# Conv mixer of the first token tile moved beside the second half of the expert gather

## The chip, the cores and the metric

One core of one Trainium2 chip runs the whole program. The metric is the time of one execution on the device, in microseconds (us). TensorE is written PE, VectorE DVE, ScalarE ACT, GpSimd POOL, SyncE SP. SP and POOL issue DMA transfers.

## What is computed

One token sequence of 256 tokens with 1024 channels passes two blocks, all in float32.

- Block one: a hybrid mixer (short convolutions and a gated delta rule), cross attention to 256 memory tokens, and an expert layer. In the expert layer each token picks 8 x 16 = 128 of 16384 experts; `y = sum_e gate_e * gelu(x . u_e) * v_e`. Row e of the table holds `u_e` and `v_e`, 8 KB together. Then comes an RMS norm (`norm_final`).
- Block two, first layer, the convolution mixer (`h` is the normed and modulated input):

```
a, b, g = split(h @ w_in, 3)
y = a * sigmoid(b)
y = depthwise_conv(y, dw, 31 taps, 15 zeros on both sides) + db
y = silu(layernorm(y)) * silu(g)
x = x + gate * (y @ w_out)
```

- Block two, second layer: a pooling mixer with the same frame (`v, g = split(h @ w_in)`, window means, a grouped product, `w_out`).

## The kernel before

**Layout.** Activations lie with channels on the partitions: `hA`, `xn`, `yc` are 128 partitions x 8 blocks (KB) x 256 tokens. The tokens form two tiles of 128. Weights come in "units" of 128 x 4096 floats (2 MB), loaded by SP in the order of `LOADS`, each into the slot that `LOAD_SLOT` gives it; SP waits in order for each slot to be free.

**Stages.** `chain(0)` takes the first tile through mixer, attention and routing scores. `chain(1)` does it for the second tile, with the gather of the first tile's experts beside it. The gather goes on after `chain(1)`, and then the last stage does both tiles of block two.

**The gather.** It has 256 gathers (`GATHERS`) of 128 rows x 8 KB = 1 MB each, issued by POOL (L433) as soon as the entry of an 8-deep ring is free (`row_free`). Two gathers make a slot (`slot(s)`, 128 slots), 16 slots a group of 32 tokens (`q`, `p = divmod(s, 16)`). In slot s, DVE multiplies the two landed rows with the tokens and sums them (L1522), ACT applies Gelu (L1057), DVE builds two small scaled matrices (`diag`, L1540), and PE multiplies the value halves with them (L576) and frees the ring entries. In between DVE does routing steps of later groups (`ROUTE_STEPS`: four per slot in slots 56 to 63, two in 64 to 111). `repeated_tokens` (PE L541, ACT L1002) prepares the next group's tokens at p = 10 to 13. In the last group the norm of the first 224 tokens is done inside the slots (`h3_squares`, `h3_sums`, `h3_roots`, `h3_normed`, `h3_shift`), the last 32 tokens after it.

**Order on the engines.** Every engine's program is written out by hand, and each runs in order. SP reaches the first unit of the last stage, `cv_ab0`, after all units of `chain(1)`, and waits there until the last row has landed:

```
                if (t, u) == (2, "cv_ab0"):
                    sp.wait_ge(sem(f"row_in{RING - 1}"), 16 * (GATHERS // RING))
```

**The last stage.** PE does the value and gate products: `cv_ab0` to `cv_ab3` hold two channel blocks each, 128 columns of a and 128 of b. A "half" is 2 x 8 matmuls of 256 columns into one of four PSUM banks. `first_half` (L849) does the first of them in two tiles, since the last 32 tokens come late; `last_half` (L869) does the other 7, then three halves of g. ACT makes `sigmoid(b)` (L1311), DVE multiplies it with a into the padded `ypad` (`glu`, L1905), which frees the bank. DVE then runs the 31 taps of blocks 0 to 5 over 256 tokens and of block 6 over the first 128 (`conv_taps`, L1917 to L1925). PE convolves block 7 and the second tile of block 6 with diagonal matrices (L896) that ACT builds (L1330). When all blocks are in `yc`, PE sums them for the layer norm's mean (L908), and everything after it depends on that.

The functions that the diff touches:

Of the kernel before, what the change touches and what calls it, by code (L numbers as in the profile page):

```python
# [11 lines left out]
P = 128  # L12
D = 1024
# [24 lines left out]
for _name, _w in (("ones", P), ("eps", 1), ("one", 1), ("iota16", 16), ("ident", P), ("upto", P), ("whole", P),  # L38
# [28 lines left out]
PAIRS = [(t, f"{u}{h}") for t in range(TT) for u in CHAIN_UNITS[t] for h in (("a", "b") if u.startswith("mem") else ("",))]  # L67
PAIR_NO = {p: i for i, p in enumerate(PAIRS)}
# [81 lines left out]
def build(nc, x_t, mem_t, cols_d, c_d, const_d, small_d, keys_d, units_d, grp_d, mod_d, uv_d, out_d, dbg=None):  # L150
    with ExitStack() as ctx:
# [77 lines left out]
        w_pq1 = area(R, 4096).rearrange("p (k n) -> p k n", k=KB)  # L229
# [24 lines left out]
        all_scores = area(M4, 2048)  # L254
        x_rep = [area(M4 + 2048 + 1024 * i, 1024) for i in range(2)]
# [21 lines left out]
        hB = blocks(area(12288, 2048), KB)  # L277
        ypad = area(0, 8 * 286).rearrange("p (b t) -> p b t", b=KB)
        sgb = blocks(area(2304, 512), 2)
        odd_taps = area(2816, S)  # L280
        tap_diag = [area(a, CV_TAPS * P).rearrange("p (a c) -> p a c", a=CV_TAPS) for a in (M4, 14336)]
        yc, gT, ycn = (blocks(area(5120 + 2048 * i, 2048), KB) for i in range(3))
        vpad = area(14336, 8 * 272).rearrange("p (b t) -> p b t", b=KB)
        win = [area(16512 + 544 * i, 544).rearrange("p (b t) -> p b t", b=2) for i in range(4)]
        pooled = blocks(area(18944, 2048), KB)
        count_inv = area(20992, 1024)
        sq_all = blocks(area(M3, 2048), KB)
        h4_sums = blocks(area(M2, 512), 2)
        roots = area(M3 + 2048, 2 * S).rearrange("p (i n) -> p i n", i=2)
# [85 lines left out]
        def _(sp):  # L375
            sp.dma_start(hA[:, :, tokens(0)], x_t[:, :, tokens(0)]).then_inc(sem("x_in0"), 16)
            sp.dma_start(cols[:], cols_d).then_inc(sem("cols_in"), 16)
            for n, (t, u) in enumerate(LOADS):
                slot = LOAD_SLOT[n]
                before = [LOADS[i] for i in range(n) if LOAD_SLOT[i] == slot]  # L380
                if (t, u) == (2, "cv_ab0"):
                    sp.wait_ge(sem(f"row_in{RING - 1}"), 16 * (GATHERS // RING))
                if (t, u) == (2, "cv_ab2"):
                    sp.wait_ge(sem("chain_done"), TT)
                    sp.wait_ge(sem("row_free6"), GATHERS // RING)
                    sp.wait_ge(sem("row_free7"), GATHERS // RING)
# [7 lines left out]
                if u == "cv_g0":  # L394
# [6 lines left out]
                elif u == "grp":  # L401
                    sp.dma_start(wring[:, slot, 0:4, :].rearrange("p k n -> p (k n)"), grp_d).then_inc(sem(f"w_in{slot}"), 16)
# [10 lines left out]
            for i in range(4):  # L413
                need(sp, "result", 2 * (i + 1))
                sp.dma_start(out_d[:, 2 * i:2 * i + 2], hB[:, 2 * i:2 * i + 2]).then_inc(sem("stored"), 16)
# [22 lines left out]
        def _(pe):  # L438
# [115 lines left out]
            def h3_sums(i, half):  # L554

                if i == 0:
                    need(pe, "h3_squares", half + 1)
                    if half == 0:
                        aux_begin("h3.0")
                for k in range(4 * half, 4 * half + 4):  # L560
                    weight = gain2[:, k:k + 1].broadcast_to([P, P]) if i else ones
                    mm = pe.matmul(aux_ps[:, S * i:S * i + H3_N], lhsT=weight, rhs=sq_most[:, k, :], start=(k == 0), stop=(k == KB - 1))
                if i and half:
                    post(mm, "aux")

            def slot(s):
# [14 lines left out]
                if q == GROUPS - 1 and 7 <= p < 11:  # L581
                    h3_sums((p - 7) // 2, (p - 7) % 2)
# [250 lines left out]
            aux_begin("h3.1")  # L833
            post(pe.matmul(aux_ps[:, 0:2 * G], lhsT=ones, rhs=last_sums.rearrange("p i n -> p (i n)"), start=True, stop=True), "aux")

            def first_half():

                load = LOAD_NO[2, "cv_ab0"]
                w = wring[:, LOAD_SLOT[load]]
                pe.wait_ge(sem(f"w_in{LOAD_SLOT[load]}"), 16 * LOAD_COUNT[load])  # L840
                p = FIRST_LAST["cv_ab0"]
# [1283 lines left out]
```

## Time and profile before

| | |
|---|---|
| median of 3 runs | 1198.71 us (1197.43 to 1200.72) |
| profiled execution: its own time | 1200.98 us |
| its span, first to last instruction | 1199.2 us |
| PE busy | 881.1 us (73%) |
| DVE busy | 815.8 us (68%) |
| ACT busy | 256.3 us (21%) |
| DMA moved | 402.51 MB, mean 336 GB/s |
| mean granted PE clock | 0.805 of full |

The shares are means over stages that are limited by different things, so the profile is read stage by stage. Each float32 matmul leaves two records of PE (and two weight loads, PEld). [...]

### The profile page before, as it was taken

Reading aid. Unit: us, or ns where it says so; the run is one execution under the profiler, and the core shown is the slowest. Engines: PE = TensorE matmul, PEld = TensorE weight load, DVE = VectorE, ACT = ScalarE, POOL = GpSimd, SP = SyncE. Lnnn points to the kernel's source line nnn. Section 1 sums busy time; section 2 is a strip of 40 time slices with the busy share of each in tenths; the row PEclk is TensorE's granted clock in tenths of the full one; section 3 lists DMA queues with packets and bytes.
Section 4 is the critical chain, followed back from the end, with each engine's and each line's share of the span. In section 5 each row is a group of like instructions: output and inputs, shape, how many; then the busy total and the mean of one; then the engine's idle time right before and its main releaser. Section 6 shows DMA issues by size and latency. Waiting matters only on the chain. (4 is left out here: it accounts for less than half of the span.)

```text
span 1199.2 us, 17385 instructions
## 1 busy us (share of the span) xinstructions
PE 881.1 (73%) x6808; PEld 667.9 (56%) x6808; DVE 815.8 (68%) x2091; ACT 256.3 (21%) x530; POOL 319.6 (27%) x284
## 2 busy tenths in 40 slices
PE   6999999886786895868444444444445499999998
PEld 6899697875675672745121111211212198888887
DVE  5666555687898767756798777777765689953411
ACT  2411111135222223121021011111100324143100
POOL 0001000142243333414555454544444100000000
PEclk9899999997898797987555555555556699999999
DMA  9977696799999999999999999999999845313230
GB/s 354 393 276 312 246 393 264 272 421 423 403 417 422 415 422 421 422 420 381 421 421 421 421 421 421 421 421 422 419 416 421 333 180 181 117 71 140 107 141 36
DMA packets 51554, 402.51 MB, mean 336 GB/s; under 512 B 5648, under 2 KB 7952, under 8 KB 9104
## 3 DMA queue, kind: packets, MB, share of 16 engines
q0 software_dynamic: 40320, 293.62, 59.7%
q1 hardware_dynamic: 10288, 105.62, 22.1%
q10 hardware_dynamic: 864, 2.16, 0.5%
q8 instruction: 54, 0.88, 0.3%
q14 instruction: 28, 0.23, 0.0%
HBM read 400.32 MB, written 1.05 MB: 335 GB/s over the span
## 5 line engine op out<-in xcount | busy, mean ns | idle before, releaser
L576 PE MATMUL ps<-arena 128*32 128x256 f32 x1536 | 161.4, 561 | 223.2 <-DVE arena L1540 223.1
L433 POOL DMA_INDIRECT arena<-uv_dram,arena x192 | 229.5, 1196 | 342.3 <-PE ps L576 270.9
L1522 DVE CUSTOM_DVE_ANT_0 arena<-arena 128x1024 f32<-128x1024 f32 x192 | 232.2, 1225 | 90.2 <-DMA arena<-uv_dram,arena 84.8
L576 PEld LDWEIGHTS ps<-arena 128*32 128x32 f32 x1536 | 52.6, 144 | 313.9 <-DVE arena L1540 266.5
L869 PE MATMUL ps<-xn,wring 128*128 128x256 f32 x576 | 125.0, 379 | 0.0
L1057 ACT ACTIVATE gel<-dots 128x2 f32<-128x2 f32 x128 | 26.0, 203 | 436.3 <-DVE dots L1522 401.7
L869 PEld LDWEIGHTS ps<-xn,wring 128*128 128x128 f32 x576 | 109.3, 190 | 14.8
L487 PE MATMUL ps<-xn,wring 128*128 128x128 f32 x896 | 113.0, 288 | 3.4 <-DMA wring<-units_dram 1.8
L487 PEld LDWEIGHTS ps<-xn,wring 128*128 128x128 f32 x896 | 109.5, 203 | 10.5 <-issue 6.5
L433 POOL DMA_INDIRECT wring<-uv_dram,arena x64 | 76.9, 1201 | 93.9 <-PE ps L576 83.8
L576 PE MATMUL ps<-wring,arena 128*32 128x256 f32 x512 | 51.3, 538 | 64.3 <-DVE arena L1540 64.3
L1522 DVE CUSTOM_DVE_ANT_0 wring<-wring,arena 128x1024 f32<-128x1024 f32 x64 | 77.2, 1222 | 24.0 <-DMA wring<-uv_dram,arena 23.7
L1540 DVE TENSOR_SCALAR arena<-const,gel,arena 128x32 f32<-128x32 f32 x256 | 65.0, 306 | 30.9 <-ACT gel L1057 27.8
L1922 DVE SCALAR_TENSOR_TENSOR arena<-arena,cols 128x256 f32<-128x256 f32 (+1 forms) x203 | 77.4, 460 | 0.6
L487 PE MATMUL ps<-arena,wring 128*128 128x128 f32 x576 | 69.0, 281 | 1.8 <-DVE arena L1766 1.8
L487 PEld LDWEIGHTS ps<-arena,wring 128*128 128x128 f32 x576 | 66.9, 195 | 5.9 <-issue 3.8
L576 PEld LDWEIGHTS ps<-wring,arena 128*32 128x32 f32 x512 | 16.9, 139 | 91.6 <-DVE arena L1540 82.7
L425 POOL DMA_DIRECT2D arena<-mod_dram x24 | 12.9, 541 | 180.7 <-DVE modc L1848 145.1
L1848 DVE CUSTOM_DVE_ANT_0 arena<-arena 128x1024 f32<-128x1024 f32 x48 | 56.8, 1223 | 3.9 <-DMA arena<-mod_dram 1.8
L515 PEld LDWEIGHTS ps<-xn,wring 128*128 128x128 f32 x384 | 48.8, 208 | 5.3 <-issue 5.3
L515 PE MATMUL ps<-xn,wring 128*128 128x128 f32 x384 | 51.6, 295 | 0.0
L869 PE MATMUL ps<-arena,wring 128*128 128x256 f32 x224 | 49.9, 382 | 1.6 <-DVE arena L1950 1.6
(270 smaller groups left out, 1161.5 us busy)
## 6 DMA issues: line engine op xcount, KB each, us to landing
wring<-units_dram SPq DMA_DIRECT2D x46, 2048.0 KB, 10.0
arena<-mod_dram POOLq DMA_DIRECT2D x24, 1024.0 KB, 9.6
arena<-uv_dram,arena POOLq DMA_INDIRECT x192
wring<-units_dram SPq DMA_DIRECT2D x2, 1024.0 KB, 7.3
arena<-units_dram SPq DMA_DIRECT2D x1, 2048.0 KB, 8.9
hA<-x_t_dram SPq DMA_DIRECT2D x2, 512.0 KB, 7.8
arena<-mem_t_dram SPq DMA_DIRECT2D x1, 1024.0 KB, 9.6
arena<-keys_dram ACTq DMA_DIRECT2D x2, 512.0 KB, 6.9
```

Source lines behind the costliest of these rows:

```text
L425: pool.dma_start(mod_w[:, i % MOD_BUFFERS].rearrange("p b d -> p (b d)"), mod_d[i]).then_inc(sem(f"mod_in{i % MOD_BUFFERS}"), 16)
L433: pool.indirect_dma_start(ring[b], None, uv_d, bass.IndirectOffsetOnAxis(ap=idx[:, n:n + 1], axis=0)).then_inc(sem(f"row_in{b}"), 16)
L487: mm = pe.matmul(out[:, j * P:(j + 1) * P], lhsT=lhsT, rhs=src[:, k, :], start=(k == 0), stop=(k == KB - 1))
L515: mm = pe.matmul(out[:, g * P:(g + 1) * P], lhsT=w[:, k, g * P:(g + 1) * P], rhs=xn[:, k, tokens(t)], start=(k == 0), stop=(k == KB - 1))
L576: mm = pe.matmul(acc_ps(q)[G * c:G * (c + 1), :], lhsT=diag[:, s % 2, j, :], rhs=ring[b][:, D + 256 * c:D + 256 * (c + 1)], start=(p == 0 ...
L869: mm = pe.matmul(out[:, j * S:(j + 1) * S], lhsT=w[:, k, (2 * i + j) * P:(2 * i + j + 1) * P], rhs=rhs[:, k, :], start=(k == 0), stop=(k = ...
L1057: post(act.activation(gel[:, s % 2], dots[:, s % 2], ACT.Gelu), "gelu")
L1522: post(V.tensor_tensor_reduce(out=ring[b][:, 0:D], in0=ring[b][:, 0:D], in1=x_rep[q % 2], scale=1.0, scalar=0.0, op0=ALU.mult, op1=ALU.add ...
L1540: post(V.tensor_scalar(diag[:, s % 2, j], cst("stack"), gel[:, s % 2, j:j + 1], gate[:, n:n + 1], ALU.mult, ALU.mult), "diag")
L1848: post(V.tensor_tensor_reduce(out=w, in0=w, in1=silu_c, scale=1.0, scalar=0.0, op0=ALU.mult, op1=ALU.add, accum_out=modc[:, m:m + 1]), "mo ...
L1922: last = post(V.scalar_tensor_tensor(out=acc, in0=x, scalar=w, in1=acc, op0=ALU.mult, op1=ALU.add), "tap")
```

## The change

Work of the last stage that concerns only the first token tile is moved into slots 68 to 115 of the gather.

- **Loads.** SP no longer waits for the last row before `cv_ab0`. `cv_ab0` and `cv_ab1` go into slots 0 and 1 once `chain(1)` has used these up, `cv_ab2` and `cv_ab3` into two more places of 2 MB (`w_more`) after `chain(1)`. All four stay resident until the last stage. `cv_g0` and `cv_g1` wait for ring entries 6, 7 and 0, 1. The last stage's units use six places instead of three.
- **Norm of the first tile.** It is done in group 4 (slots 68 to 76) for 128 tokens, and in group 7 for the next 96. The final gain (`h3_final`) is applied in place in `hA`, four operations in each of four slots, instead of 8 operations into `hB` in the last stage.
- **Value and gate.** In slots 76 to 91 PE does `gate_products`: 8 matmuls of 128 columns a slot. ACT makes the sigmoid as `0.5 * tanh(b / 2) + 0.5` (two operations, slots 79 to 93), DVE the product (`glu_half`, slots 80 to 94).
- **Taps.** In slots 82 to 113 ACT builds 8 diagonal matrices a slot (`diagonals`, 7 in every fourth) and PE multiplies with them (`conv_chunk`) over the 113 tokens whose windows end within the first tile. `conv_out` (ACT) moves each block's sum into `yc`. In an engine's slot, ACT does these ahead of its Gelu, and PE behind the gather's matmuls.
- **Routing.** The second tile's routing steps start at slot 52 instead of 56: three a slot to slot 71, one to 75, two to 107.
- **The last stage.** PE does only the second tile's a and b (`second_tile`), block 0 in parts of 96 and 32 tokens. DVE runs the taps of blocks 0 to 5 over the other 143 tokens, PE those of blocks 7 and 6. The results stay in `hA`, and buffers are laid out anew.

```diff
+LAST_SLOT = {"cv_ab0": 0, "cv_ab1": 1, "cv_ab2": 3, "cv_ab3": 4, "cv_g0": 2, "cv_g1": 5, "cv_out0": 0, "cv_out1": 1,
+             "pl_v0": 3, "pl_v1": 4, "pl_g0": 2, "pl_g1": 5, "grp": 0, "pl_out0": 1, "pl_out1": 3}
 LOAD_SLOT = ([i % 3 for i in range(len(CHAIN_UNITS[0]) - 1)] + [PQ1_SLOT] + [1 - i % 2 for i in range(len(CHAIN_UNITS[1]))]
-             + [i % 3 for i in range(len(LAST_UNITS))])
+             + [LAST_SLOT[u] for u in LAST_UNITS])
...
+PAIRS += [(1, f"ab{k}") for k in range(KB)]
...
-for _s in range(56, 64):
-    ROUTE_STEPS[_s] = [(8 + (_s - 56) // 4, 4 * ((_s - 56) % 4) + i) for i in range(4)]
-for _s in range(64, 64 + 48):
-    ROUTE_STEPS[_s] = [(10 + (_s - 64) // 8, 2 * ((_s - 64) % 8) + i) for i in range(2)]
+_steps = [(r, i) for r in range(ROUNDS // 2, ROUNDS) for i in range(TOPK)]
+for _s in range(52, 108):
+    _n = 3 if _s < 72 else 1 if _s < 76 else 2
+    ROUTE_STEPS[_s], _steps = _steps[:_n], _steps[_n:]
+assert not _steps
 CHAIN_STEPS = [53, 52]
 
-H3_N = S - G
-H3_PARTS = (slice(0, H3_N), slice(H3_N, S))
+H3_GROUPS = (GROUPS // 2, GROUPS - 1)
+H3_PARTS = (slice(0, P), slice(P, S - G), slice(S - G, S))
+
+CUT = P - CV_TAPS // 2
+CHUNK_TAPS = 8
+CHUNKS = -(-CV_TAPS // CHUNK_TAPS)
+AB_SLOT = PER_TILE + 12
+GLU_SLOT = AB_SLOT + 4
+CONV_SLOT = AB_SLOT + 6
...
+    first = CHUNK_TAPS * (c % CHUNKS)
+    return c // CHUNKS, range(first, min(first + CHUNK_TAPS, CV_TAPS))
...
-                if (t, u) == (2, "cv_ab0"):
-                    sp.wait_ge(sem(f"row_in{RING - 1}"), 16 * (GATHERS // RING))
-                if (t, u) == (2, "cv_ab2"):
+                if (t, u) in ((2, "cv_ab2"), (2, "cv_ab3")):
                     sp.wait_ge(sem("chain_done"), TT)
-                    sp.wait_ge(sem("row_free6"), GATHERS // RING)
-                    sp.wait_ge(sem("row_free7"), GATHERS // RING)
+                elif (t, u) in ((2, "cv_g0"), (2, "cv_g1")):
+                    for b in (6, 7) if u == "cv_g0" else (0, 1):
+                        sp.wait_ge(sem(f"row_free{b}"), GATHERS // RING)
...
+            def gate_products(b, j):
+
+                load = LOAD_NO[2, f"cv_ab{b // 2}"]
+                out = pair_ps(1, f"ab{b}")
+                if j == 0:
+                    pe.wait_ge(sem(f"w_in{LOAD_SLOT[load]}"), 16 * LOAD_COUNT[load])
+                    n = PAIR_NO[1, f"ab{b}"]
+                    pe.wait_ge(sem(f"pair_free{n % PAIR_BANKS}"), n // PAIR_BANKS)
+                    need(pe, "shifted0", 1)
+                w = weights(2, f"cv_ab{b // 2}")
+                for k in range(KB):
+                    mm = pe.matmul(out[:, j * P:(j + 1) * P], lhsT=w[:, k, (2 * (b % 2) + j) * P:(2 * (b % 2) + j + 1) * P],
+                                   rhs=xn[:, k, tokens(0)], start=(k == 0), stop=(k == KB - 1))
+                if j:
+                    post(mm, "pairs")
+
+            def conv_chunk(c):
+
+                b, taps = chunk_taps(c)
+                need(pe, "tap_diag", c + 1)
+                if c % CHUNKS == 0:
+                    need(pe, "glu", b + 1)
+                    tile_begin(f"cv{b}")
+                for i, tap in enumerate(taps):
+                    mm = pe.matmul(tile_ps(f"cv{b}")[:, 0:CUT], lhsT=tap_chunk[c % 2][:, i], rhs=ypad[:, b, tap:tap + CUT],
+                                   start=(tap == 0), stop=(tap == CV_TAPS - 1))
+                post(mm, "tiles" if c % CHUNKS == CHUNKS - 1 else "conv_sums")
...
-                if q == GROUPS - 1 and 7 <= p < 11:
-                    h3_sums((p - 7) // 2, (p - 7) % 2)
+                if q in H3_GROUPS and p in (5, 6):
+                    h3_sums(H3_GROUPS.index(q), p - 5)
+                if 0 <= s - AB_SLOT < 2 * KB:
+                    gate_products((s - AB_SLOT) // 2, (s - AB_SLOT) % 2)
+                if 0 <= s - CONV_SLOT < KB * CHUNKS:
+                    conv_chunk(s - CONV_SLOT)
...
+            def second_tile(b, parts=(tokens(1),)):
+
+                p = FIRST_LAST["cv_ab0"] + b
+                if p >= LAST_BANKS:
+                    pe.wait_ge(sem(f"last_free{p % LAST_BANKS}"), p // LAST_BANKS)
+                for n in parts:
+                    if n.stop == S and b == 0:
                         need(pe, "shifted_last", 1)
                     for j in range(2):
                         for k in range(KB):
-                            mm = pe.matmul(out[:, j * S + t * P:j * S + (t + 1) * P], lhsT=w[:, k, j * P:(j + 1) * P],
-                                           rhs=xn[:, k, tokens(t)], start=(k == 0), stop=(k == KB - 1))
+                            mm = pe.matmul(last_ps(p)[:, j * P + n.start - P:j * P + n.stop - P],
+                                           lhsT=weights(2, f"cv_ab{b // 2}")[:, k, (2 * (b % 2) + j) * P:(2 * (b % 2) + j + 1) * P],
+                                           rhs=xn[:, k, n], start=(k == 0), stop=(k == KB - 1))
                 post(mm, "last_pairs")
...
-            for i, (b, first, n) in enumerate(((7, 0, S), (6, P, P))):
-                need(pe, "tap_diag", CV_TAPS * (i + 1))
-                need(pe, "glu", b + 1)
-                out = tile_begin("conv6")[:, 0:n] if i else ps[:, 7, 0:n]
+            for i, b in enumerate((7, 6)):
+                need(pe, "tap_diag", KB * CHUNKS + i + 1)
+                need(pe, "glu", KB + b + 1)
+                out = (tile_begin("conv6") if i else ps[:, 7])[:, 0:S - CUT]
                 for tap in range(CV_TAPS):
-                    mm = pe.matmul(out, lhsT=tap_diag[i][:, tap, :], rhs=ypad[:, b, first + tap:first + tap + n],
+                    mm = pe.matmul(out, lhsT=tap_diag[i][:, tap, :], rhs=ypad[:, b, CUT + tap:S + tap],
                                    start=(tap == 0), stop=(tap == CV_TAPS - 1))
...
+            def gate_half(b):
+
+                pair_ready(act, 1, f"ab{b}")
+                if b >= 2:
+                    need(act, "glu", b - 1)
+                go(act.activation(sgb[:, b % 2, 0:P], pair_ps(1, f"ab{b}")[:, P:2 * P], ACT.Tanh, scale=0.5), "act_step")
+                go(act.activation(sgb[:, b % 2, 0:P], sgb[:, b % 2, 0:P], ACT.Copy, bias=0.5, scale=0.5), "sig_b")
+
+            def diagonals(c):
+
+                if c >= 2:
+                    used = c - 2
+                    if used % CHUNKS == CHUNKS - 1:
+                        tile_ready(act, f"cv{used // CHUNKS}")
+                    else:
+                        need(act, "conv_sums", used // CHUNKS * (CHUNKS - 1) + used % CHUNKS + 1)
+                b, taps = chunk_taps(c)
+                for i, tap in enumerate(taps):
+                    ins = act.activation(tap_chunk[c % 2][:, i], ident, ACT.Copy, scale=col("cv_dw", 8 * tap + b))
+                post(ins, "tap_diag")
+
+            def conv_out(b):
+
+                tile_ready(act, f"cv{b}")
+                tile_used_wait(act, act.activation(yc[:, b, 0:CUT], tile_ps(f"cv{b}")[:, 0:CUT], ACT.Identity, bias=col("cv_db", b)), f"cv{b}")
+                signal(act, "conv_pe")
...
+                if s >= AB_SLOT + 3 and (s - AB_SLOT - 3) % 2 == 0 and (s - AB_SLOT - 3) // 2 < KB:
+                    gate_half((s - AB_SLOT - 3) // 2)
+                if 0 <= s - CONV_SLOT < KB * CHUNKS:
+                    diagonals(s - CONV_SLOT)
+                if s > CONV_SLOT + CHUNKS and (s - CONV_SLOT - 1) % CHUNKS == 0 and (s - CONV_SLOT - 1) // CHUNKS <= KB:
+                    conv_out((s - CONV_SLOT - 1) // CHUNKS - 1)
...
+            def h3_final(part, half):
+
+                n = H3_PARTS[part]
+                for k in range(4 * half, 4 * half + 4):
+                    ins = V.scalar_tensor_tensor(out=hA[:, k, n], in0=hA[:, k, n], scalar=col("norm_final", k), in1=rms[:, 0, n],
+                                                 op0=ALU.mult, op1=ALU.mult)
+                go(ins)
+
+            def glu_half(b):
+
+                need(dve, "sig_b", b + 1)
+                pair_used_wait(dve, V.tensor_tensor(ypad[:, b, 15:15 + P], pair_ps(1, f"ab{b}")[:, 0:P], sgb[:, b % 2, 0:P], ALU.mult), 1, f"ab{b}")
+                signal(dve, "glu")
...
+                if s == PER_TILE + 2:
+                    go(V.memset(ypad[:, :, 0:15], 0.0))
+                    go(V.memset(ypad[:, :, 15 + S:], 0.0))
+                if s >= GLU_SLOT and (s - GLU_SLOT) % 2 == 0 and (s - GLU_SLOT) // 2 < KB:
+                    glu_half((s - GLU_SLOT) // 2)
...
-                last_used_wait(dve, V.tensor_tensor(ypad[:, k, 15:15 + S], last_ps(p)[:, 0:S], sgb[:, k % 2], ALU.mult), p)
+                need(dve, "sig_b", KB + k + 1)
+                last_used_wait(dve, V.tensor_tensor(ypad[:, k, 15 + P:15 + S], last_ps(p)[:, 0:P], sgb[:, k % 2, P:S], ALU.mult), p)
                 signal(dve, "glu", 1)
 
             def conv_taps(b, first=0, end=CV_TAPS):
 
                 last = counts.get("tap", 0)
-                n = P if b == 6 else S
+                out = yc[:, b, CUT:S]
                 for tap in range(first, end):
                     w = col("cv_dw", 8 * tap + b)
-                    x = ypad[:, b, tap:tap + n]
-                    acc = odd_taps[:, 0:n] if tap % 2 else yc[:, b, 0:n]
+                    x = ypad[:, b, CUT + tap:S + tap]
+                    acc = odd_taps if tap % 2 else out
...
-            for b in range(4, KB - 1):
+            for b in range(4, KB - 2):
```

## Rows read from the trace of the kernel before

**Rows 1.** Windows: engines busy (records), clock, DMA share, GB/s.

```profile
330.00:560.00 230.00, 179.80 (x1726) 138.48 (x1724) 169.69 (x451) 57.25 (x110) 86.66 (x74) 0.86 1.01 415
800.00:930.00 130.00, 60.15 (x509) 24.66 (x510) 90.12 (x230) 14.15 (x39) 58.93 (x51) 0.54 1.01 420
1000.00:1040.00 40.00, 40.00 (x187) 35.19 (x186) 39.35 (x101) 13.61 (x38) 0.00 (x0) 1.00 0.44 158
```

**Rows 2.** The chain of waits: start, length, what.

```profile
935.73 14.96 DMA wring<-uv_dram,arena
...
959.17 8.41 PE ps L849 x64
967.59 69.07 PE ps L869 x320
1036.65 20.31 PE ps L896 x124
...
1094.48 3.59 PE ps L921 x32
```

**Rows 3.** SyncE: its longest wait, then the issues after it.

```profile
SPq L405 <- DMA wring<-uv_dram,arena: 416.8, 1, 416.8
950.71 24.14 SPq L405 DMA_DIRECT2D wring<-units_dram  x4
```

**Rows 4.** Windows of 4 and 5 us; columns as in rows 1.

```profile
550.00:555.00 5.00, 5.00 (x53) 4.29 (x52) 0.69 (x4) 0.20 (x1) 1.88 (x2) 1.00 0.96 354
958.00:962.00 4.00, 3.52 (x18) 3.52 (x19) 2.72 (x7) 2.21 (x5) 0.00 (x0) 0.55 0.97 418
962.00:966.00 4.00, 4.00 (x39) 4.00 (x38) 2.55 (x8) 0.00 (x0) 0.00 (x0) 1.00 1.03 442
```

**Rows 5.** TensorE in the timeline: start, length, records in one piece.

```profile
18.29 1.85 PE L628 MATMUL ps<-small_w,xn 128*128 128x8 f32 x16
...
309.83 1.07 PE L576 MATMUL ps<-arena 128*32 128x256 f32 x16 [0.95 <-DVE arena L1540]
...
695.99 1.93 PE L576 MATMUL ps<-arena 128*32 128x256 f32 x16 [3.04 <-DVE arena L1540]
697.70 1.57 PE L541 MATMUL ps<-const,xn 128*32 128x128 f32 x32
```

**Rows 6.** VectorE in the timeline, last stage.

```profile
968.17 0.42 DVE L1905 TENSOR_TENSOR arena<-ps,arena 128x256 f32<-128x256 f32 x1 [3.43 <-ACT arena L1311]
...
1036.73 11.56 DVE L1922 SCALAR_TENSOR_TENSOR arena<-arena,cols 128x256 f32<-128x256 f32 x29
...
1048.79 0.34 DVE L1917 TENSOR_SCALAR arena<-arena,cols 128x128 f32<-128x128 f32 x1
...
1049.24 7.70 DVE L1922 SCALAR_TENSOR_TENSOR arena<-arena,cols 128x128 f32<-128x128 f32 x29
1056.97 0.29 DVE L1925 TENSOR_TENSOR arena<-arena 128x128 f32<-128x128 f32 x1
```

**Rows 7.** ScalarE in the timeline, slots 76 to 78, then last stage.

```profile
694.81 0.20 ACT L1057 ACTIVATE gel<-dots 128x2 f32<-128x2 f32 x1 [3.76 <-DVE dots L1522]
695.04 1.28 ACT L995 ACT_TABLE_LOAD   x1
696.33 0.22 ACT L995 ACTIVATE arena<-arena 128x16 f32<-128x16 f32 x1
...
702.79 0.20 ACT L1057 ACTIVATE gel<-dots 128x2 f32<-128x2 f32 x1
705.85 0.20 ACT L1057 ACTIVATE gel<-dots 128x2 f32<-128x2 f32 x1 [2.86 <-DVE dots L1522]
...
988.76 3.03 ACT L1330 ACTIVATE arena<-const,cols 128x128 f32<-128x128 f32 x10
```

**Rows 8.** Windows beside the second chain; columns as in rows 1.

```profile
330.00:340.00 10.00, 9.32 (x120) 7.89 (x119) 9.46 (x26) 1.96 (x4) 4.02 (x3) 1.00 0.99 418
390.00:400.00 10.00, 9.53 (x49) 5.68 (x50) 8.62 (x23) 3.00 (x7) 3.70 (x4) 0.50 1.01 419
```

More of the change, by code:

```diff
@@ L107 @@
                                     "scores00", "scores01", "scores10", "scores11")]
+TILES += [f"cv{b}" for b in range(KB)]
 TILES += ["conv6", "mean", "var", "ss_m1.0", "ss_m1.1"]
@@ L401, in _ @@
                 elif u == "grp":
-                    sp.dma_start(wring[:, slot, 0:4, :].rearrange("p k n -> p (k n)"), grp_d).then_inc(sem(f"w_in{slot}"), 16)
+                    sp.dma_start(weights(t, u)[:, 0:4, :].rearrange("p k n -> p (k n)"), grp_d).then_inc(sem(f"w_in{slot}"), 16)
                 else:
@@ L832, in _ @@
             need(pe, "last_sums", 1)
-            aux_begin("h3.1")
+            aux_begin("h3.2")
             post(pe.matmul(aux_ps[:, 0:2 * G], lhsT=ones, rhs=last_sums.rearrange("p i n -> p (i n)"), start=True, stop=True), "aux")
[L836 to L841, printed above, removed]
-                out = last_ps(p)
-                for t in range(TT):
-                    need(pe, "shifted0", 1)
-                    if t:
+            def second_tile(b, parts=(tokens(1),)):
[4 more added lines that the diff above has]
+                    if n.stop == S and b == 0:
                         need(pe, "shifted_last", 1)
@@ L855, in last_half @@
                 load = LOAD_NO[2, u]
-                w = wring[:, LOAD_SLOT[load]]
+                w = weights(2, u)
                 p = FIRST_LAST[u] + i
@@ L1309, in gate_sigmoid @@
                 if k >= 2:
-                    need(act, "glu", k - 1)
-                go(act.activation(sgb[:, k % 2], last_ps(FIRST_LAST["cv_ab0"] + k)[:, S:], ACT.Sigmoid), "sig_b")
+                    need(act, "glu", KB + k - 1)
+                go(act.activation(sgb[:, k % 2, P:S], last_ps(FIRST_LAST["cv_ab0"] + k)[:, P:S], ACT.Sigmoid), "sig_b")
             def gate_silu(u, i):
@@ L1324, in _ @@
             table(False)
-            go(act.activation(warm[:], cst("one"), ACT.Sigmoid), "warm")
+            go(act.activation(warm[:], cst("one"), ACT.Sigmoid), "act_step")
             gate_sigmoid(0)
@@ L1329, in _ @@
                 for tap in range(CV_TAPS):
-                    post(act.activation(tap_diag[i][:, tap], ident, ACT.Copy, scale=col("cv_dw", 8 * tap + b)), "tap_diag")
+                    ins = act.activation(tap_diag[i][:, tap], ident, ACT.Copy, scale=col("cv_dw", 8 * tap + b))
+                    if tap == CV_TAPS - 1:
+                        post(ins, "tap_diag")
                     if tap % 10 == 3 and 2 + 4 * i + tap // 10 < KB:
@@ L1489, in group_done, with h3_normed @@
                 signal(dve, "h2y")
-            def h3_normed(half):
-                n = H3_PARTS[0]
-                need(dve, "h3_root", 1)
+            def h3_normed(part, half):
+                n = H3_PARTS[part]
+                need(dve, "h3_root", part + 1)
                 for k in range(4 * half, 4 * half + 4):
```

167 lines of the change are left out of this document (85 added, 82 removed).

## Prediction

> **What bounds the kernel now.** I read the busy times by stretch first. During the gather after the second chain, DMA is at its full share, 420 GB/s, while PE is busy 60 of 130 us at a granted clock near half, DVE 90 and ACT 14 [rows 1]. In the last stage it is the other way round: PE fills 40 of 40 us at full clock and DVE 39.35, while DMA moves 158 GB/s. So there are two stages with different bounds. The chain of waits says the same: to 950.7 us it goes through transfers of about 15 us each [rows 2], and from 959.17 through PE without a gap to the mean at 1056.96, of which 20.31 us are convolution and the rest products. There DVE ends its last tap at 1057.26 [rows 6], so PE and DVE are level at the mean. Last, SyncE's queue: it stood 416.8 us at the wait in front of `cv_ab0` and then issued four units of 2 MB in one go [rows 3]. These four load while DMA has time to spare.
>
> **What leaves the last stage, PE.** A 128-column record costs 3.59 / 32 = 0.112 us (32 records of L921), a 256-column one 69.07 / 320 = 0.216 us [rows 2]. Each of blocks 1 to 7 is 32 records, so these seven go from 7 x 32 x 0.216 = 48.3 to 7 x 32 x 0.112 = 25.1 us: 23.2 us less. Block 0 was 64 records of 128 columns in 8.41 us, part of it at the lower clock [rows 2, 4]. It becomes 32 records of 96 and 32 of 32 columns. A record of 8 columns costs 1.85 / 16 = 0.116 us [rows 5], as much as one of 128, so the weights set the price and I count no gain (bounds 0 and, in proportion to columns, 4.2 us). The convolution becomes 124 records of 143 columns. Between the two prices that is 0.112 + 15/128 x 0.104 = 0.124, so 15.4 us in place of 20.31: 4.9 less. PE reaches the mean 23.2 + 4.9 = 28.1 us earlier, at 1028.9 on the old scale.
>
> **What leaves it, DVE.** 29 multiply-adds take 11.56 us at 256 columns and 7.70 at 128 [rows 6], 0.399 and 0.266 each, so 0.281 at 143. There are 174 in blocks 0 to 5: 174 x 0.118 = 20.5 us. The half of block 6 (1048.79 to 1057.26) falls away, 8.5. The 12 other taps, 6 additions and 8 gate products shrink by the same slope of 0.00104 us a column, about 2.9 together. DVE still starts with block 0's gate and ends at 1057.3 - 31.9 = 1025.4, 3.5 us ahead of PE. So PE sets the mean and the 28.1 us count. Banks are no new wait: DVE gives one back each 16 x 0.281 + 0.5 = 5 us from 968 on, while PE wants block 7's at about 989, three steps after the first (983). ACT's diagonals, 0.303 each [rows 7], are 18.8 us of 60. The 8 operations of `norm_final` that leave DVE stood in front of the first gate, where DVE then waited 3.43 us for ACT [rows 6], so they give nothing. The other loads (g units, `count_inv`) run at a DMA that is under half full. After the mean nothing changes in amount, and PE is as full.
>
> **What the gather gains.** Four units are 4 x 2.097 = 8.39 MB. They now start near 551 to 570 us, where DMA has a share of 0.96 to 1.01, and push every later row back. At 421 GB/s they cost 19.9 us. The bounds are 442 GB/s, which the old loads reached in 962 to 966, and 354 GB/s, the rate in 550 to 555 [rows 4]: 19.0 and 23.7. This is the main price: in the old place the same bytes cost nothing, since PE did not wait for them.
>
> **What lies beside the gather, per slot of 4.97 us** (2.1 MB at 421 GB/s). PE's gather part costs 1.07 us at full and 1.93 at half clock [rows 5]. The gate part is 16 records, 1.8 us at full clock; so is the tap part (113 columns, again priced by weights). Slots 82 to 91 hold both: 1.07 + 1.8 + 1.8 = 4.7 us. Slots 76 to 81 and 92 to 113 hold one, 2.9 us at full clock or 1.93 + 3.6 = 5.5 at half. If the clock stays low, PE has no gap left. What it did after a full stretch is seen at the start of the last stage: 0.55 in 958 to 962, 1.00 from 962 [rows 4]. ACT's part is 8 x 0.303 = 2.4 us, every second slot 0.6 more for the sigmoid, and Gelu. DVE gets 0.3 us every second slot, two memsets, and one routing step more or less. This covers the cost as long as the work keeps up with DMA.
>
> Its delay matters less than its amount: a gather waits 14.96 us for its transfer in a ring turn of 8 x 2.49 = 19.9 [rows 2], so about 10 us of lateness fit before DMA runs dry. Slot 77 shows it: its Gelu came 8.0 us after slot 76's, 3.0 late, the next followed after 3.1 [rows 7], and DMA stayed at 1.01. The tightest places are those where ACT waits in a slot for the token copies of the slot before (p = 11 and 13), since PE now does gate and tap products ahead of L541 (1.6 us). For slot 91 I get 0.5 + 4.7 + 1.6 + 0.6 + 0.6 + 2.4 + 0.3 = 10.7 us after slot 90's Gelu, 5.7 late; slot 93 adds nearly 4. Slots 107 and 109 are about 3 late each. So lateness comes near the 10 us once. I put 1.0 us for it, bounds 0 and (ten slots at half clock, 1.93 + 7.2 = 9.1 us, 4.1 too long each, less 10) 31.
>
> [...] Tanh now stands between Gelus. The row shows a load of 1.28 us when ACT changes function, with the next activation 0.01 us after it [rows 7]; were Tanh in another table than Gelu, two loads a pair of slots make ACT 2 x 2.7 + 0.6 + 2.6 = 8.6 of 9.9 us, still covered, so the sum stays. [...]
>
> **Sum.** -28.1 + 19.9 + 1.0 = -7.2 us. The profiled execution took 1200.98 us, 1.8 more than its span and 2.3 more than the median of 1198.71. I take the difference over unchanged: 1193.8 on that execution, 1191.5 on the median.
>
> **Rivals.**
> - *The work beside the gather binds, and the kernel is slower.* In slots 82 to 91 PE needs 4.7 of 4.97 us even at full clock. At half clock it needs 9.1, and the loss of 31 us gives 1198.7 - 28.1 + 19.9 + 31 = 1221.5. It decides at 8.2 us of loss over 38 slots. For it: PE has been busy 9.53 of 10 us at a clock of 0.50 [rows 8]. Against: in 330 to 340 PE was busy 9.32 and DVE 9.46 of 10 at full clock and DMA at 0.99 [rows 8], and the second chain ran 230 us at 415 GB/s with PE 78% busy [rows 1].
> [...]
> - *The loads fill holes.* They start where the rate was 354 GB/s [rows 4]. If the 67 GB/s lacking for some 15 us are room, 2.4 us come back, and with the two cheaper bounds (19.0, and some of block 0's 4.2) it ends at 1184 to 1187.
> - *Loads free altogether* (the change only gains): 1171.6. Against it stands the share of 1.01; 2 in 100.
>
> **How the numbers follow.** Gather bound by bytes, as summed: 0.54, with 1187 to 1195. Binds in places: 0.22. Binds throughout, 1202 to 1222: 0.15. Holes filled: 0.07. Free: 0.02. A difference of 0.3%, 3.6 us, is about what a measurement of this kernel can tell, so faster is below 1195.1 and slower above 1202.3. Faster: 0.54 + 0.07 + 0.02 + a sixth of 0.22 = 0.67. Same: 0.18. Slower: 0.15. The range 1185 to 1206 leaves out about 0.05 below and 0.12 above.
>
> **What would show it.** L405 issues four units near 551 to 570, and the last row lands near 971, not 951. DMA stays at 1.00 or more from 570 to 960. Slot lengths stay at 4.97 but for those after p = 10. From the first product of the last stage to the mean it takes about 70 us instead of 97.8, DVE's last tap lies before PE's last tap record, and from the mean to the end it takes 142 us as before. I am wrong if DMA's share falls in 695 to 910, if DVE ends its taps after PE, or if the last row lands 25 or more us late.

## Result

Over 15 runs each the changed kernel takes 1194.05 us (1191.71 to 1200.94), the kernel before 1199.03 (1197.17 to 1202.97). The ratio is 0.9969, with a 95% interval of 0.9954 to 0.9983: 3.7 us faster (2.0 to 5.5); the two medians lie 5.0 apart. The forecast was 7.2 us, so the direction held and the size was about twice the measured one.

The profiled execution of the changed kernel took 1200.94 us, the longest of the 15. Read alone it says "no change" against the 1200.98 of before; two more profiles of it (below) took 1196.19 and 1190.80 us. First the chain of waits in the last stage, columns as in [rows 2]; the lines moved, L899 is the second tile's value and gate, L947 the convolution.

```profile
963.69 14.59 DMA wring<-uv_dram,arena
...
986.76 33.89 PE ps L899 x288
1020.65 20.72 PE ps L920 x96
1041.38 15.12 PE ps L947 x124
1056.49 3.45 PE ps L957 x16
```

The last row lands at 978.28 instead of 950.69, 27.6 us later, and from the first product to the mean it takes 69.73 us instead of 97.79, 28.1 less. So the last stage gave what was forecast, and the gather took nearly all of it back. Where the gather lost it stands in the busy times by stretch, columns as in [rows 1]:

```profile
570.00:700.00 130.00, 52.62 (x476) 22.34 (x468) 98.07 (x288) 21.21 (x49) 56.55 (x48) 0.54 1.01 420
720.00:790.00 70.00, 60.23 (x618) 49.80 (x618) 55.04 (x155) 34.09 (x107) 34.35 (x30) 0.97 1.01 419
790.00:830.00 40.00, 28.90 (x291) 22.10 (x289) 23.67 (x73) 23.48 (x75) 14.38 (x13) 0.83 0.83 318
830.00:890.00 60.00, 41.49 (x400) 31.05 (x400) 44.36 (x116) 32.03 (x106) 26.47 (x22) 0.89 1.01 420
890.00:910.00 20.00, 16.06 (x167) 12.09 (x166) 10.96 (x23) 13.34 (x45) 10.36 (x9) 0.83 0.93 356
```

DMA stays at 1.01 but for two holes, 790 to 830 and 890 to 910. In the long stretch where PE is fullest, 60.23 of 70 us, there is none. The first hole is slots 91 to 95. ACT's timeline there (L1144 is Gelu, L1051 takes the next group's tokens, L1097 and L1098 are the gate's Tanh and Copy, L1110 the diagonals):

```profile
785.29 0.20 ACT L1144 ACTIVATE gel<-dots 128x2 f32<-128x2 f32 x1 [0.91 <-DVE dots L1625]
793.32 0.58 ACT L1051 COPY arena<-ps 128x512 f32<-128x512 f32 x1 [7.83 <-PE ps L562]
794.08 0.28 ACT L1097 ACTIVATE arena<-ps 128x128 f32<-128x128 f32 x1 [0.17 <-ACT arena L1051]
794.39 0.31 ACT L1098 ACTIVATE arena<-arena 128x128 f32<-128x128 f32 x1
794.73 2.44 ACT L1110 ACTIVATE arena<-const,cols 128x128 f32<-128x128 f32 x8
797.08 0.33 ACT L1116 ACTIVATE arena<-ps,cols 128x113 f32<-128x113 f32 x1
797.59 0.20 ACT L1144 ACTIVATE gel<-dots 128x2 f32<-128x2 f32 x1 [0.17 <-ACT arena L1116]
...
800.65 0.20 ACT L1144 ACTIVATE gel<-dots 128x2 f32<-128x2 f32 x1 [0.52 <-DVE dots L1625]
809.04 0.58 ACT L1051 COPY arena<-ps 128x512 f32<-128x512 f32 x1 [8.19 <-PE ps L562]
...
812.51 0.19 ACT L1144 ACTIVATE gel<-dots 128x2 f32<-128x2 f32 x1
```

ACT waits 7.83 and 8.19 us for tokens (L562) that PE makes behind the slot's products. The Gelus of slots 91 and 93 come 12.3 and 11.9 us after those of 90 and 92, where 4.97 keeps pace with DMA. PE in the same time (L625 the gather's matmuls, L598 gate, L611 taps, L562 tokens):

```profile
787.42 1.07 PE L625 MATMUL ps<-arena 128*32 128x256 f32 x16 [1.00 <-DVE arena L1652]
788.42 2.05 PE L598 MATMUL ps<-xn,arena 128*128 128x128 f32 x16
790.31 1.94 PE L611 MATMUL ps<-arena 128*128 128x113 f32 x16
792.18 1.08 PE L562 MATMUL ps<-const,xn 128*32 128x128 f32 x32
798.18 1.94 PE L625 MATMUL ps<-wring,arena 128*32 128x256 f32 x16 [4.93 <-DVE arena L1652]
800.05 3.17 PE L598 MATMUL ps<-xn,arena 128*128 128x128 f32 x16
803.06 1.94 PE L611 MATMUL ps<-arena 128*128 128x113 f32 x16
804.92 1.07 PE L625 MATMUL ps<-arena 128*32 128x256 f32 x16
805.92 2.04 PE L611 MATMUL ps<-arena 128*128 128x113 f32 x16
807.89 1.08 PE L562 MATMUL ps<-const,xn 128*32 128x128 f32 x32
```

Slot 92's Gelu (800.65) follows slot 91's after 3.1 us, but slot 92's gather part on PE starts only at 804.92: slot 91's products stand ahead of it, the gate part in 3.17 us instead of the 2.05 of slot 90, at a mean granted clock of 0.62 (800.0 to 803.2) instead of 1.00. So the ring entries are freed late twice in a row, and POOL, which issues the gathers, waits for PE to free them:

```profile
799.57 1.85 POOL L454 DMA_INDIRECT wring<-uv_dram,arena  x1 [8.55 <-PE ps L625]
...
814.47 1.85 POOL L454 DMA_INDIRECT arena<-uv_dram,arena  x1 [5.92 <-PE ps L625]
```

### The profile page after: what moved, and what is told of

Its sections match the earlier page's. It is cut to its first block and busy times, and to the rows that moved or that the text cites. A ratio compares the mean times of both kernels' runs of the same rounds, so it can differ in the third digit from the quotient of the medians.

```text
span 1199.1 us, 19278 instructions
## 1 busy us (share of the span) xinstructions
PE 927.5 (77%) x7592; PEld 741.5 (62%) x7592; DVE 788.2 (66%) x2085; ACT 339.6 (28%) x816; POOL 317.3 (26%) x284
## 5 line engine op out<-in xcount | busy, mean ns | idle before, releaser
L625 PE MATMUL ps<-arena 128*32 128x256 f32 x1536 | 139.9, 496 | 175.2 <-DVE arena L1652 175.1
L625 PEld LDWEIGHTS ps<-arena 128*32 128x32 f32 x1536 | 48.3, 131 | 238.7 <-DVE arena L1652 197.9
L1144 ACT ACTIVATE gel<-dots 128x2 f32<-128x2 f32 x128 | 25.9, 203 | 347.4 <-DVE dots L1625 329.4
L508 PEld LDWEIGHTS ps<-xn,wring 128*128 128x128 f32 x896 | 107.4, 200 | 11.5 <-issue 6.1
L625 PE MATMUL ps<-wring,arena 128*32 128x256 f32 x512 | 46.9, 499 | 65.4 <-DVE arena L1652 65.3
L1110 ACT ACTIVATE arena<-const,cols 128x128 f32<-128x128 f32 x248 | 75.8, 388 | 16.7 <-PE ps L611 16.2
L611 PEld LDWEIGHTS ps<-arena 128*128 128x128 f32 x496 | 65.2, 212 | 10.4 <-issue 9.5
L611 PE MATMUL ps<-arena 128*128 128x113 f32 x496 | 70.1, 300 | 0.0
L625 PEld LDWEIGHTS ps<-wring,arena 128*32 128x32 f32 x512 | 15.9, 131 | 85.9 <-DVE arena L1652 77.1
L536 PEld LDWEIGHTS ps<-xn,wring 128*128 128x128 f32 x384 | 50.8, 215 | 5.7 <-issue 5.7
L2032 DVE SCALAR_TENSOR_TENSOR arena<-arena,cols 128x143 f32<-128x143 f32 x174 | 49.3, 361 | 0.6
```

The lines of the kernel that those rows point to most:

```text
L508: mm = pe.matmul(out[:, j * P:(j + 1) * P], lhsT=lhsT, rhs=src[:, k, :], start=(k == 0), stop=(k == KB - 1))
L536: mm = pe.matmul(out[:, g * P:(g + 1) * P], lhsT=w[:, k, g * P:(g + 1) * P], rhs=xn[:, k, tokens(t)], start=(k == 0), stop=(k == KB - 1))
L611: mm = pe.matmul(tile_ps(f"cv{b}")[:, 0:CUT], lhsT=tap_chunk[c % 2][:, i], rhs=ypad[:, b, tap:tap + CUT], start=(tap == 0), stop=(tap == C ...
L625: mm = pe.matmul(acc_ps(q)[G * c:G * (c + 1), :], lhsT=diag[:, s % 2, j, :], rhs=ring[b][:, D + 256 * c:D + 256 * (c + 1)], start=(p == 0 ...
L1110: ins = act.activation(tap_chunk[c % 2][:, i], ident, ACT.Copy, scale=col("cv_dw", 8 * tap + b))
L2032: last = post(V.scalar_tensor_tensor(out=acc, in0=x, scalar=w, in1=acc, op0=ALU.mult, op1=ALU.add), "tap")
```

## Experiments

Each ran beside the kernel before on the same chip: 1 to 4 on one chip, 5 to 8 on a second, 9 and 10 on a third. The ratio is always to that kernel. Besides it I use differences of Gelu times inside one profile: slots 44 to 74 (the four loads fall there), slots 74 to 127 (the added products), and slot 127 to the end of the execution. "Late" is what a slot's Gelu has lost against a pace of 4.97 us a slot. The kernel before has 145.9, 267.5 and 249.0 us.

**1. Tokens first.** In PE's slot the tokens go ahead of the products.

```diff
+                if p in (10, 12) and q + 1 < GROUPS:
+                    ...
+                    repeated_tokens(q + 1, p // 2 - 5)
                 if 0 <= s - AB_SLOT < 2 * KB:
                     gate_products((s - AB_SLOT) // 2, (s - AB_SLOT) % 2)
                 if 0 <= s - CONV_SLOT < KB * CHUNKS:
                     conv_chunk(s - CONV_SLOT)
-                if p in (10, 12) and q + 1 < GROUPS:
-                    ...
-                    repeated_tokens(q + 1, p // 2 - 5)
```

> The changed kernel, but in TensorE's slot the next group's tokens (L562 of the changed kernel, p = 10 and 12) come ahead of the gate and tap products instead of behind them. Nothing is left out. Theory A (order): what the gather lost beyond the bytes of the four units is lost in slots 90 to 93 and 107 to 110, where ScalarE waits 8 us for these tokens and the Gelu intervals are 12.3 and 11.9 us, so that the ring of rows runs dry. With the order turned round ScalarE's wait falls to about 4 us, the intervals to 8 or 9 us, DMA's share stays at 1.00 or more from 790 to 830 us (0.83 in the changed kernel's profile), the last row lands near 971 us instead of 978, and the time is 1189 to 1192 us, 2 to 5 below the changed kernel. Theory B (amount): TensorE has 4.75 us of work in a slot of 4.97, and that alone makes it fall behind; the order changes nothing, DMA's share still falls below 0.9, and the time stays within 1 us of the changed kernel's.

Measured: 1191.23 us, ratio 0.9929 (0.9901 to 0.9957). The stretch (columns as in [rows 1]), and ACT at slots 90 and 91:

```profile
790.00:830.00 40.00, 29.64 (x322) 22.84 (x315) 32.01 (x91) 26.33 (x85) 18.18 (x17) 0.96 1.01 414
```

```profile
780.50 0.20 ACT L1144 ACTIVATE gel<-dots 128x2 f32<-128x2 f32 x1 [0.91 <-DVE dots L1625]
784.64 0.59 ACT L1051 COPY arena<-ps 128x512 f32<-128x512 f32 x1 [3.94 <-PE ps L562]
```

The wait is 3.94 us, the intervals 8.4 and 7.8, and slots 74 to 127 take 267.1 us where the changed kernel takes 274.8. The last row lands at 965.95, 12.3 us before that of the changed kernel: 7.6 of it in slots 74 to 127, and 3.8 because slot 44 came that much earlier. The same amount of work in another order loses nothing there: theory A, and B falls. This rests on the profile; the times of this kernel and of the changed one on this chip (1193.0, experiment 4) have intervals that overlap.

**2. Loads early, nothing else.** In the kernel before:

```diff
-                if (t, u) == (2, "cv_ab0"):
-                    sp.wait_ge(sem(f"row_in{RING - 1}"), 16 * (GATHERS // RING))
```

> The kernel before, with one wait of SyncE gone: cv_ab0 and cv_ab1 are loaded as soon as the second chain has used up their places (slots 0 and 1 of the ring of weights), cv_ab2 and the rest wait as before. Nothing else moves, so only the price of loading beside the gather is seen. Theory A (bytes): each unit of 2.1 MB pushes the last row back by 5.0 us, and the time is 10 us above the kernel before, 1209. Theory B (holes): the loads begin where the rate was 354 to 385 GB/s, so 2 to 3 us of the 10 are room, and it is 1206 to 1207. Theory C (free): no difference.

Measured: 1209.04 us, ratio 1.0092 (1.0066 to 1.0118), 11.0 us slower (7.9 to 14.1) for two units. C is out. The times lie nearer to theory A (10 us) than to B, whose 7 to 8 us touch the lower end of the interval. But in the profile slots 44 to 74 take 154.1 us, 8.2 and 7.4 more than in the two profiles of the kernel before, which is B's size. Two units don't decide between A and B.

**3. One tap of eight beside the gather.** In `conv_chunk` and `diagonals`; the last matmul of a block still ends the sum (`stop`). It leaves out 216 of the first tile's 248 taps:

```diff
-                for i, tap in enumerate(taps):
+                for i, tap in enumerate(taps[:1]):
```

> The changed kernel with one diagonal matrix and one matmul in each of the 32 tap chunks beside the gather instead of 8 (7): 217 of the 248 taps of the first tile's 113 tokens are left out, everything else and all waits stay. TensorE's slot falls from 4.75 to about 3.1 us, ScalarE's by 2.1 us. Theory A (order and amount together make the lateness): without the 1.6 and 2.1 us the Gelu intervals at slots 91 and 93 are about 8.5 us, DMA stays at 1.00 or more, the last row lands near 971 us and the time is 1189 to 1191. If instead the units cost more than their bytes (each load slows the gather by more than 5 us), the last row stays near 978 and the time near 1194.

Measured: 1189.45 us, ratio 0.9934 (0.9913 to 0.9955). Slots 44 to 74 take 165.5 us, 74 to 127 267.4, and the last row lands at 965.2. The intervals at slots 91 and 93 are 10.3 and 7.9, more than the 8.5 expected. PE's clock is 0.59 in this stretch now, and its gate part there takes 3.5 and 3.8 us instead of 2.05:

```profile
790.00:830.00 40.00, 25.67 (x211) 13.51 (x212) 32.98 (x93) 9.47 (x28) 20.11 (x17) 0.59 0.96 382
```

DMA dips a little to 0.96, but by slot 127 nothing is lost. So a lateness of 6.4 us at slot 93 is absorbed, and the changed kernel's 12.3 us is not. The units cost no more than their bytes.

**4. The changed kernel again.** Unaltered.

> The changed kernel once more, unaltered, for a second profile and a time on the same chip as the others: 1194 us. Its one profile fell on an execution of 1200.9 us, the slowest of 15. If the loss at slots 90 to 93 and 107 to 110 is what differs between its executions, a profile nearer to the median shows the same Gelu intervals of about 12 us, but a smaller dip of DMA's share there, and the last row lands at 971 to 975 us.

Measured: 1193.0 us, ratio 0.9963 (0.9942 to 0.9984). The profile is of an execution of 1196.19 us. The intervals are 12.3 and 12.2 us, slots 74 to 127 take 274.9. The hole is the same as in the first profile, so my guess that it makes the difference between these two was wrong: slot 44 came at 534.1 us instead of 539.3, before any of the moved work but the first load. The last row lands at 973.3, within the 971 to 975 expected.

**5. Tokens first, and part of block 0 beside the gather.** On top of the first experiment:

```diff
+                if s == SLOTS - 2:
+                    need(pe, "shifted0", 2)
+                    second_tile(0, H3_PARTS[1:2], False)
...
-            need(pe, "shifted0", 2)
-            second_tile(0, H3_PARTS[1:])
+            second_tile(0, H3_PARTS[2:])
```

> Tokens first as in the first experiment, and the 96-token part of block 0's value and gate (32 records of TensorE) is done in slot 126, once the norm of these tokens is there, instead of first in the last stage; only the 32-token part of block 0 stays there. Nothing is left out. Theory A (the last stage is bound by TensorE, the gather by its bytes): the 32 records cost 3.6 us at full clock and up to 7 at half, and leave the bounding stage for one where TensorE is busy 3.9 of 10 us, so the time is 3.5 to 5 us below that of tokens first, 1186 to 1188. Rival B (the start of the last stage is set by the norm of the last 32 tokens and the clock): TensorE then waits for these tokens or starts at the lower clock with other work, and less than 2 us come back.

Measured: 1193.39 us, ratio 0.9961 (0.9942 to 0.9981). Theory A predicted a gain of 3.5 to 5 us over tokens first (ratio 0.9929), and none came. From slot 127 to the end it takes 225.4 us, tokens first 225.7 in a profile in which the clock fell (last section), the changed kernel without that fall 221.4 to 221.7. After the 96-token part (first line) PE waits for the last tokens' norm, its last 1.83 us right ahead of the second line, and the first products run at a clock of 0.50:

```profile
965.55 5.97 PE L625 MATMUL ps<-xn,wring 128*128 128x96 f32 x32
...
978.51 7.83 PE L625 MATMUL ps<-xn,wring 128*128 128x32 f32 x35 [1.83 <-DVE xn L2012]
```

The 256 records of the last stage take 34.60 us, 5.9 more than at 0.112 each, as the clock stays at 0.50 for the first 12 us. Rival B.

**6. ACT takes the tokens one slot later.** PE's order is that of the changed kernel.

```diff
-                if p in (11, 13) and q + 1 < GROUPS:
-                    repeated_tokens(q + 1, p // 2 - 5)
+                later = 1 if q >= GROUPS // 2 else 0
+                if p - later in (11, 13) and q + 1 < GROUPS:
+                    repeated_tokens(q + 1, (p - later) // 2 - 5)
```

> The changed kernel with TensorE's order as it is; only ScalarE takes the next group's tokens (L1051 of the changed kernel) one slot later in groups 4 to 6, at p = 12 and 14 instead of 11 and 13. TensorE's amount and order are the same, ScalarE's wait of 8 us ahead of its Gelu is gone, since the tokens are long there. Nothing is left out. Theory A (the wait of ScalarE on the slot before holds the Gelu back): intervals at slots 91 to 94 stay below 8 us, DMA at 1.00 in 790 to 830, slot 127 comes about 267 us after slot 74 instead of 275, time 1188 to 1191. Rival B (TensorE's own order or amount): slot 127 stays 272 us or more after slot 74 and the time within 1 us of 1193.5.

Measured: 1189.81 us, ratio 0.994 (0.9917 to 0.9962). ACT at slots 91 to 93, and the stretch:

```profile
782.37 0.20 ACT L1145 ACTIVATE gel<-dots 128x2 f32<-128x2 f32 x1 [1.05 <-DVE dots L1626]
785.44 0.59 ACT L1051 COPY arena<-ps 128x512 f32<-128x512 f32 x1 [2.87 <-PE ps L562]
...
788.50 0.19 ACT L1145 ACTIVATE gel<-dots 128x2 f32<-128x2 f32 x1
...
792.31 0.20 ACT L1145 ACTIVATE gel<-dots 128x2 f32<-128x2 f32 x1
```

```profile
790.00:830.00 40.00, 30.32 (x303) 22.00 (x304) 31.20 (x88) 26.26 (x85) 18.26 (x16) 0.87 1.01 415
```

No interval at slots 91 to 94 is over 6.1 us, slot 93 is not late at all, and slots 74 to 127 take 267.0 us. Neither PE's order nor its amount was changed, only what ACT waits for ahead of its Gelu. With the first experiment this shows the loss to come from that wait, from both of its ends: this kernel's slots 74 to 127 and those of experiments 1, 5, 9 and 10 take 267.0 to 267.2 us with all the work in them.

**7. The kernel before again.** Unaltered.

> The kernel before, unaltered, for a second profile. In its first profile slot 0's Gelu came at 246.6 us, in those of four other kernels with the same code up to there at 240 to 242. If that start differs from execution to execution, and not from kernel to kernel, this profile starts its slots at 240 to 246 again, slot 127 follows 705.4 us after slot 0, and the execution takes 954 us beyond slot 0 in any case.

Measured: 1197.06 us, ratio to itself 0.9995 (0.9973 to 1.0016). Slot 0 came at 243.0 us; slot 127 followed 709.2 us later, not 705.4, and the execution took 958.9 us beyond slot 0, not 954, so this stretch too differs between executions. Of the 3.8 us 2.4 lie before slot 44 (537.4). From there the three stretches take 146.7, 268.1 and 249.8 us, each 0.6 to 0.8 more than in the first profile.

**8. The changed kernel a third time.** Unaltered.

> The changed kernel, unaltered, for a third profile: slot 127 733 to 734 us after slot 0 (28 more than before), 275 after slot 74, and the end of the execution 955 us after slot 0 as in the first two. Its median time is 1193 to 1194.

Measured: 1195.52 us, over the 1193 to 1194 expected; ratio 0.9979 (0.9959 to 0.9999). The profiled execution took 1190.80 us. Slot 44 came at 530.2, slots 74 to 127 took 271.4 us. The first hole is the same (12.3 and 12.2 us), the second nearly gone: 9.3 and 9.0 at slots 107 and 109 instead of 10.9 and 9.0. The expected 275 was wrong here: against the mean of before (267.8) the loss in this stretch is 3.7 to 7.2 us, by execution. Slot 127 came 730.3 us after slot 0, not 733 to 734.

**9. Copies later, block 0 whole.** On top of the sixth:

```diff
-            second_tile(0, H3_PARTS[1:])
+            second_tile(0)
```

> Copies later as in the sixth experiment, and block 0's value and gate of the second tile in one part: TensorE waits for the last 32 tokens' norm (1.8 us later) and then does 32 records of 128 columns instead of 32 of 96 and 32 of 32. Nothing is left out. In the sixth and the first experiment the clock rose to 1.00 and fell back to 0.50 for some 6 us in the first 12 us of the last stage, while TensorE worked without a gap, and the 288 records of these blocks took 38.1 us instead of 34. Theory A (the fall hangs on the records of 32 columns): with them gone the clock rises once and stays, the second tile's products end 25.1 + 1.8 + 5 to 7 = 32 to 34 us after the first product would have started, 4 to 6 us sooner than in the sixth experiment, and the time is 1184 to 1187. Rival B (the fall comes by chance or from the state before the stage): it falls again or not as it likes; only the 32 records' own time less the wait, about 1.8 us, comes back, 1188.

Measured: 1188.92 us, ratio 0.9931 (0.9913 to 0.9949). **10. The sixth again**, beside it:

> The kernel of the sixth experiment once more, unaltered, beside the ninth on the same chip: 1189 to 1190 us, slot 127 about 431.8 us after slot 44, and a second look at the clock in the first 16 us of the last stage. If the fall to 0.50 belongs to this kernel it is there again with 38.1 us for the 288 records; if it is chance, these take 34 us as in the three profiles of the changed kernel.

Measured: 1188.97 us, ratio 0.9946 (0.9927 to 0.9965). Here the 288 records take 34.40 us, in the sixth's profile 38.13. The kernel is the same, so the fall of the clock belongs to the execution. The ninth shows no fall either, which then says nothing about theory A of that experiment; it is not shown. From slot 127 to the end the ninth takes 220.8 us and the tenth 221.9. The ratios of the two don't differ beyond their intervals.

Of the kernels that leave nothing out, those of experiments 1, 9 and 6 (again in 10) are the fastest: 0.9929, 0.9931, and 0.994 and 0.9946 of before, against 0.9969, 0.9963 and 0.9979 for the change.

## Why the prediction was right in direction and wrong in size

**The last stage on PE: right.** Forecast 28.1 us less to the mean, measured 97.79 - 69.73 = 28.1. A record of 143 columns cost 15.12 / 124 = 0.122 us (forecast 0.124). Each matmul leaves two records here: 31 taps for each of two blocks are 62 matmuls and 124 records. Block 0 gained nothing, as assumed, because its 32-column records cost as much as wider ones (32 of them 3.7 us, 0.115 each): 33.89 us less 224 x 0.112 leaves 8.8, against 8.41 before. From slot 127 to the end the three profiles have 221.4 to 221.7 us against 249.0 and 249.8.

**DVE ahead of PE: right.** Its last addition ends at 1053.5, 3.0 us before PE's last tap record (1056.5); forecast 3.5. Columns as in [rows 6]:

```profile
1045.04 8.15 DVE L2032 SCALAR_TENSOR_TENSOR arena<-arena,cols 128x143 f32<-128x143 f32 x29
1053.22 0.31 DVE L2035 TENSOR_TENSOR arena<-arena 128x143 f32<-128x143 f32 x1
```

**The four units: right, to about 1 us.** Forecast 19.9 us, measured from slot 44 to 74: 165.5, 165.6 and 167.5 us against 145.9 and 146.7, a difference of 19.9 between the means. The six other kernels with all four units there take 164.5 to 166.6 us; the mean of all nine is 165.6, 19.2 more. That is nearer to 19.9 than to the 17.5 that filled holes would leave, but up to a microsecond or so may be room, and experiment 2 leaves it open too. That they are free is refuted by experiment 2.

**The amount beside the gather: right.** PE's slot takes 4.75 us where both parts lie in it (gather parts start at 758.03 and 762.79; forecast 4.7), and DMA stays at 1.01. The rival "the work binds throughout" is out: experiment 6 has all of it and loses nothing in slots 74 to 127.

**The lateness at p = 10 to 13: the step that failed.** The prediction named the place and put 1.0 us for it. Over slots 74 to 127 the three profiles took 274.8, 274.9 and 271.4 us, those of before 267.5 and 268.1: 5.9 us between the means. What it had too small:

- Slot 91: 10.7 us after slot 90's Gelu, and it was 12.3. DVE finishes routing steps behind that Gelu, so PE starts 2.1 us after it, not 0.5.
- Slot 93: "adds nearly 4", and it added 5.0 to the 7.3 of slot 91. Slot 92 follows after 3.1 us, but PE needs 4.75 us for a slot at a clock of 1.00 and here, at 0.62, 1.1 us more for the gate part alone, and slot 91's products stand ahead of slot 92's gather part.
- Slots 107 and 109: "about 3 late each", and with intervals of 10.9 and 9.0 us they were 8.0 late together.
- The slack of the ring: "about 10 us", for which it gives no working from its 14.96 and 19.9. In the profiles a lateness of 6.4 us costs 0.3 us or nothing (experiment 3 at slot 93, experiment 8 at slot 109), while 8.0 and 8.7 us at slot 109 in the first two profiles cost some 2 us, with DMA at 0.93 and 0.95 in 890 to 910. The 12.3 to 12.7 us at slot 93 cost 4.6 to 5.8: slots 90 to 104 take 76.0 to 77.3 us, in experiments 1 and 6 71.5.

So "binds in places", given 0.22, is what happened: two of the late places empty the ring. Two of the prediction's own signs of being wrong came with it. DMA's share fell between 695 and 910, and the last row landed 27.6 us late.

**Sum.** With the measured terms it is -28.1 + 19.9 + 5.9 = -2.3 us, within the interval of 2.0 to 5.5 us faster, near its edge. The medians give more, 5.0 us. The profiles of the changed kernel reach slot 44 at 539.3, 534.1 and 530.2 us, those of before at 538.6 and 537.4, 3.4 us between the means, with the same work up to there but for the first load. No term of the prediction has this. Whether the changed kernel gets there sooner on average, or three and two profiles are too few, stays open. Until it is known, it is luck that 1194.05 lies within the 1187 to 1195 of the case as summed: by the measured terms it would be near 1196.7.

**Table loads: the term is nothing.** In slots 91 to 94 ACT's rows show no table load between Gelu, Tanh and Gelu: L1097 starts 0.17 us behind the copy, and Gelu 0.17 us behind L1116. At slot 89 a load of 1.28 us (775.57) stands ahead of a routing step's exponential, Tanh follows that without one (777.08), and a second load (779.88) stands ahead of the Gelu. The kernel before has the same two there without a Tanh (775.51 and 781.96). Over the whole execution the Gelu's line has 28 loads in the kernel before and 28 in the changed one, and Tanh's line none for its eight. The two loads a pair of slots, 2.6 us, were the author's estimate; no run shows them, and ACT loses nothing to them.

## What to carry to other kernels

Work beside a stage that is bound by DMA was free here in amount nearly up to the slot's length (4.75 of 4.97 us; 267.0 us for slots 74 to 127 in experiment 6, 267.5 and 268.1 before), but its place in each engine's order was not (274.8 us in the changed kernel). Look for the engine that waits in slot s for something another engine does late in slot s - 1, and put that thing first or take it a slot later. After a late slot the next one can come faster than the pace (3.1 us after slot 91, at a pace of 4.97), so ask whether every engine can catch up. Count as slack of the ring only a lateness that a trace shows to be harmless: here 6.4 us was, 8.0 was not. And loads moved beside such a stage cost their bytes nearly in full (19 to 20 us for four units), even where the work that they serve becomes free.

## What the runs showed of the hardware

The clock at the start of the last stage differs between executions of one kernel. In the sixth experiment it rose to 1.00, fell back to 0.50 while PE worked without a gap, and rose again; in the tenth, the same kernel, it rose once. The columns are those of [rows 1], the clock third from the end. First the sixth:

```profile
977.00:979.00 2.00, 2.00 (x20) 2.00 (x20) 0.00 (x0) 0.00 (x0) 0.00 (x0) 1.00 0.60 254
981.00:983.00 2.00, 2.00 (x11) 2.00 (x11) 0.70 (x3) 0.28 (x1) 0.00 (x0) 0.50 0.00 0
```

and the tenth:

```profile
979.00:981.00 2.00, 2.00 (x21) 2.00 (x20) 0.00 (x0) 0.00 (x0) 0.00 (x0) 1.00 0.69 295
981.00:983.00 2.00, 2.00 (x20) 2.00 (x20) 0.00 (x0) 0.28 (x1) 0.00 (x0) 1.00 0.04 16
```

It costs about 4 us (38.13 against 34.40), as much as the change itself is worth. The first experiment's profile has the same fall, with 38.27 us. What sets it is open. The time to slot 44, 530 to 539 us in twelve profiles with the same work up to there (but for the first load), varies by more than that again, which is why differences inside a profile say more than a comparison of two profiles' ends.
